# The first shift and scale, and the four open groups, by steps of 4, 4, 4, 2 and 2 tiles of rows

## What was changed

The four quarters become five steps: three of four row tiles and two of two. A step of nk tiles takes nk * 128 columns of shift and as many of scale. The shared buffers of w_ada keep their 1 MB: in a step of two tiles, one buffer holds four row tiles of 256 + 256 columns in place of two row tiles of 512 + 512, so the step has four units in place of eight, and each row of a transfer has 256 numbers in place of 512. The weights of the open groups in the last two steps come in units of two row tiles. In the last two steps VectorE's and SyncE's orders are written out; TensorE's sum for the fifth step stands behind the products of the fourth.

```diff
@@ -68,6 +68,16 @@
 FFN_PARTS = [(0, 6), (6, 5)]
 
 
+STEPS = [(0, 4), (4, 4), (8, 4), (12, 2), (14, 2)]
+
+
+def ada_units(q):
+
+
+    n = [KD * nk // 8 for _, nk in STEPS]
+    return n[q], sum(n[:q])
+
+
 class Phase:
...
@@ -93,20 +103,19 @@
             self.mod_units += 1
 
         def weight_unit(g, k0, kt, cols):
-            nonlocal weight_units
             j = len(self.units)
             self.units.append((g, k0, min(KU, kt - k0), cols))
-            self.split_at.append(2 * weight_units)
-            weight_units += 1
+            self.split_at.append(len(self.halves))
             for h in range(0, min(KU, kt - k0), 2):
                 self.items.append((2 * j + h // 2, "half", len(self.halves)))
                 self.halves.append((g, j, h // 2, k0 + h))
 
-        if quarters:
-            for k0 in range(0, KD, KU):
-                for g, (kt, cols) in enumerate(groups):
-                    weight_unit(g, k0, kt, cols)
-            self.end = [len(self.halves) - 2 * (len(groups) - 1 - g) for g in range(len(groups))]
+        if steps:
+            for k0, nk in steps:
+                for g, (_, cols) in enumerate(groups):
+                    weight_unit(g, k0, k0 + nk, cols)
+            self.end = [len(self.halves) - steps[-1][1] // 2 * (len(groups) - 1 - g)
+                        for g in range(len(groups))]
             groups = []
         head = next((g for g, x in enumerate(groups) if x is not None), 0)
...
@@ -801,8 +810,7 @@
 
 
             ph = plan.first
-            for h in range(2):
-                idx = 2 * (len(ph.groups) * q + g) + h
+            for idx in range(*first_unit(q, g)):
                 _, slot, inc, m, _, _, _, ncol = ph.half(0, idx)
                 pe.wait_ge(split_lo, 8 + m + 1)
                 for kk in range(2):
@@ -833,74 +841,94 @@
 
         def ada_sum_pe(pe, q):
 
-            pe.wait_ge(sem("ada_used"), 4 + 8 * (q + 1))
+            n, first = ada_units(q)
+            nk = STEPS[q][1]
+            pe.wait_ge(sem("ada_used"), 4 + first + n)
             pe.wait_ge(bank_free[0], fill("ada", 0, q))
-            for n in range(8):
-                mm = pe.matmul(bank[:, 0, n:n + 1], ada_acc[:, q % 2, n // 4, (n % 4) * P:(n % 4 + 1) * P],
-                               ones[:, 0:1], start=(n == 0), stop=(n == 7), skip_group_check=True)
+            for c in range(2 * nk):
+                mm = pe.matmul(bank[:, 0, c:c + 1], ada_acc[:, q % 2, c // nk, (c % nk) * P:(c % nk + 1) * P],
+                               ones[:, 0:1], start=(c == 0), stop=(c == 2 * nk - 1), skip_group_check=True)
             mm.then_inc(bank_full[0], 1)
 
+        def ada_tiles(q, u):
+
+            nk = STEPS[q][1]
+            return ada_raw[:, u % 4].rearrange("p a b c -> p (a b c)").rearrange(
+                "p (k n c) -> p k n c", n=2, c=nk * P)
+
         def ada_dve(dve, q, u):
 
-            n = 8 * q + u
-            acc = ada_acc[:, q % 2]
-            dve.wait_ge(ada_full[u % 4], 32 * (2 * q + u // 4 + 1))
+            nk = STEPS[q][1]
+            rows_ = 8 // nk
+            n = ada_units(q)[1] + u
+            acc = ada_acc[:, q % 2, :, 0:nk * P]
+            dve.wait_ge(ada_full[u % 4], 32 * (n // 4 + 1))
             if u == 0 and q >= 2:
 
                 dve.wait_ge(bank_full[0], filled("ada", 0, q - 2))
-            for kk in range(2):
-                k = 2 * u + kk
+            for kk in range(rows_):
+                k = rows_ * u + kk
                 cc = cols[:, ROW["c"] + k:ROW["c"] + k + 1]
                 if k == 0:
-                    ins = nc.vector.tensor_scalar(acc, ada_raw[:, u % 4, kk], cc, None, ALU.mult)
+                    ins = nc.vector.tensor_scalar(acc, ada_tiles(q, u)[:, kk], cc, None, ALU.mult)
                 else:
                     if kk:
-                        dve.wait_ge(sem("ada_order"), n + 1)
+                        dve.wait_ge(sem("ada_order"), ADA_ORDER[0])
                     else:
                         dve.wait_ge(sem("ada_used"), 4 + n)
-                    ins = nc.vector.scalar_tensor_tensor(acc, ada_raw[:, u % 4, kk], cc, acc,
+                    ins = nc.vector.scalar_tensor_tensor(acc, ada_tiles(q, u)[:, kk], cc, acc,
                                                          ALU.mult, ALU.add)
-                ins.then_inc(sem("ada_used") if kk else sem("ada_order"), 1)
+                if kk < rows_ - 1:
+                    ins.then_inc(sem("ada_order"), 1)
+                    ADA_ORDER[0] += 1
+                else:
+                    ins.then_inc(sem("ada_used"), 1)
+
+        ADA_ORDER = [0]
 
         def first_h_dve(dve, chain, q):
 
+            k0, nk = STEPS[q]
+            part = slice(k0, k0 + nk)
             dve.wait_ge(bank_full[0], filled("ada", 0, q))
             nc.vector.tensor_tensor(
-                mod_cols[:, 0:2 * KD].rearrange("p (s k) -> p s k", s=2)[:, :, 4 * q:4 * q + 4],
-                bank[:, 0, 0:8].rearrange("p (s k) -> p s k", s=2),
-                bias_cols[:].rearrange("p (s k) -> p s k", s=2)[:, :, 4 * q:4 * q + 4],
+                mod_cols[:, 0:2 * KD].rearrange("p (s k) -> p s k", s=2)[:, :, part],
+                bank[:, 0, 0:2 * nk].rearrange("p (s k) -> p s k", s=2),
+                bias_cols[:].rearrange("p (s k) -> p s k", s=2)[:, :, part],
                 ALU.add).then_inc(bank_free[0], 1)
             dve.wait_ge(bank_free[0], emptied("ada", 0, q))
-            at = ROW["g_pre_mix"] + 4 * q
+            at = ROW["g_pre_mix"] + k0
             chain(nc.vector.scalar_tensor_tensor(
-                a_cols[:, 0, 4 * q:4 * q + 4], mod_cols[:, KD + 4 * q:KD + 4 * q + 4], 1.0,
-                cols[:, at:at + 4], ALU.add, ALU.mult))
+                a_cols[:, 0, part], mod_cols[:, KD + k0:KD + k0 + nk], 1.0,
+                cols[:, at:at + nk], ALU.add, ALU.mult))
             if q:
 
                 dve.wait_ge(sem("first_lo"), q)
             else:
                 for b in range(4):
                     dve.wait_ge(bank_free[b], emptied("norm0", b, 1))
-            for n in range(4):
-                f = 4 * q + n
+            for n in range(nk):
+                f = k0 + n
                 ins = nc.vector.tensor_scalar(tmp[:, n // 2, n % 2, :], x_t[:, f, :], a_cols[:, 0, f:f + 1],
                                               mod_cols[:, f:f + 1], ALU.mult, ALU.add)
             ins.then_inc(sem("first_scaled"), 1)
             dve.wait_ge(sem("first_scaled"), q + 1)
             dve.wait_ge(sem("first_hi"), q + 1)
-            nc.vector.tensor_tensor(h_lo[:, 4 * q:4 * q + 4, :], tmp[:].rearrange("p a b t -> p (a b) t"),
-                                    h_hi[:, 4 * q:4 * q + 4, :].bitcast(F32), ALU.subtract
+            nc.vector.tensor_tensor(h_lo[:, part, :], tmp[:].rearrange("p a b t -> p (a b) t")[:, 0:nk, :],
+                                    h_hi[:, part, :].bitcast(F32), ALU.subtract
                                     ).then_inc(sem("first_lo"), 1)
 
         def first_h_act(act, q):
+            k0, nk = STEPS[q]
             act.wait_ge(sem("first_scaled"), q + 1)
-            nc.scalar.activation(h_hi[:, 4 * q:4 * q + 4, :], tmp[:].rearrange("p a b t -> p (a b) t"),
+            nc.scalar.activation(h_hi[:, k0:k0 + nk, :], tmp[:].rearrange("p a b t -> p (a b) t")[:, 0:nk, :],
                                  ACT.Copy).then_inc(sem("first_hi"), 1)
 
         def first_unit(q, g):
 
-            at = 2 * (len(plan.first.groups) * q + g)
-            return at, at + 2
+            groups_ = len(plan.first.groups)
+            at = groups_ * STEPS[q][0] // 2 + g * STEPS[q][1] // 2
+            return at, at + STEPS[q][1] // 2
 
         def proj_products(pe, n):
 
@@ -1432,28 +1460,39 @@
             for i in range(N_FIRST):
                 sp.dma_start(*PARAMS[i]).then_inc(sem("params_first"), 16)
             def load_ada(q, u):
-                sp.wait_ge(sem("ada_used"), 8 * q + u + 1)
+                k0, nk = STEPS[q]
+                rows_ = 8 // nk
+                sp.wait_ge(sem("ada_used"), ada_units(q)[1] + u + 1)
                 for n in range(2):
-                    sp.dma_start(ada_raw[:, u % 4, :, n, :], cut(w_ada, 2 * u, 2, n * D + q * COLS, COLS)
+                    sp.dma_start(ada_tiles(q, u)[:, :, n, :],
+                                 cut(w_ada, rows_ * u, rows_, n * D + k0 * P, nk * P)
                                  ).then_inc(ada_full[u % 4], 16)
 
             def load_first(q, g):
                 ph = plan.first
                 j = len(ph.groups) * q + g
+                k0, nk = STEPS[q]
                 c0, ncol = (Q0, Q0 + COLS, KV0, QH0)[g], ph.units[j][3]
                 sp.wait_ge(split_lo, 2 * ph.unit_number(0, j) + 2)
-                sp.dma_start(raw[:, j % 4, :, 0:ncol], cut(W_in, q * KU, KU, c0, ncol)
+                sp.dma_start(raw[:, j % 4, 0:nk, 0:ncol], cut(W_in, k0, nk, c0, ncol)
                              ).then_inc(raw_full[j % 4], 16)
 
             for u in range(8):
```

(56 more changed lines are left out.)

## The program it belongs to

```python
mod = (c @ w_ada[l] + b_ada[l])[:, None, :]
shift1, scale1, gate1, shift2, scale2, gate2 = jnp.split(mod, N_MOD, axis=-1)
h = rmsnorm(x, g_pre_mix[l]) * (1.0 + scale1) + shift1
proj = h @ w_in[l]
q_a, k_a, v_a, q_h, f_h, i_h, g_h, gate_a, gate_h = jnp.split(proj, splits, axis=-1)
...
```

## Where the time went without the edit

| | |
|---|---|
| time, median of 3 runs | 2827.33 us (2825.21 to 2829.51) |
| time of the profiled execution | 2831.67 us |
| its span in the profile | 2829.9 us |
| granted TensorE clock, mean | 0.985 |
| TensorE busy | 2727.0 us (96%) |
| VectorE busy | 1814.3 us (64%) |
| ScalarE busy | 1295.2 us (46%) |
| DMA, mean over the span | 208 GB/s |

### One profiled run, no edit

One profiled execution on the slowest core, in us unless ns is written; L12 is line 12 of the kernel. 1 busy time (PEld: TensorE's weight loads), 2 busy tenths in 40 slices (PEclk: granted clock), 3 DMA queues, 4 the chain that ended last, 5 costly groups with the idle time before them and its releaser, 6 DMA issues.

```text
span 2829.9 us, 39076 instructions
## 1 busy us (share of the span) xinstructions
PE 2727.0 (96%) x14830; PEld 2345.8 (83%) x14830; DVE 1814.3 (64%) x2013; ACT 1295.2 (46%) x1556; POOL 292.9 (10%) x161
## 2 busy tenths in 40 slices
PE   4899999999989999999998999999999999999998
PEld 4798888788778888888886989878888888888887
DVE  7976779688965556655566443656666654666555
ACT  2256554344444444444444444534555533555454
POOL 3010121100001100000100000100123110131100
PEclk8899999999999999999999999999999999999999
DMA  9975646588935557755567552554555555555553
GB/s 362 357 246 201 223 150 222 208 312 297 344 133 180 189 196 252 252 179 192 179 234 256 164 179 93 178 167 164 187 188 190 193 193 190 186 189 193 193 179 133
DMA packets 299567, 588.66 MB, mean 208 GB/s; under 512 B 12330, under 2 KB 19486, under 8 KB 298558
## 3 DMA queue, kind: packets, MB, share of 16 engines
q1 hardware_dynamic: 295128, 578.03, 58.9%
q10 hardware_dynamic: 4326, 9.09, 0.9%
HBM read 584.98 MB, written 2.10 MB: 207 GB/s over the span
## 4 chain that ended last, share of the span: by engine, by line
PE 88%; DVE 7%; issue 2%; ACT 1%; DMA 1%; POOL 0%; SPq 0%; DVEq 0%; POOLq 0%; ACTq 0%
PE psum L778 13%; PE psum L782 13%; PE psum L780 13%; PE bank L967 12%; PE psum L967 11%; PE bank L970 6%; PE psum L970 6%; DVE ada_acc L861 3%; PE psum L789 2%; PE psum L793 2%; PE psum L791 2%; DVE w_lo L736 1%; DVE mod_acc L647 1%; PE bank L940 1%; PE bank L2524 1%
## 5 line engine op out<-in xcount | busy, mean ns | idle before, releaser
L736 DVE TENSOR_TENSOR w_lo<-raw,w_hi 128x1024 fp32r<-128x1024 f32 x920 | 1166.3, 1285 | 828.6 <-ACT w_hi L724 818.2
L724 ACT ACTIVATE w_hi<-raw 128x1024 fp32r<-128x1024 f32 x920 | 954.8, 1047 | 1270.2 <-PE psum L782 578.3
L967 PE MATMUL psum<-h_both,w_hi 128*128 128x512 f32 x1408 | 495.1, 396 | 0.7 <-DVE x L2304 0.7
L967 PE MATMUL bank<-h_both,w_hi 128*128 128x512 f32 x1408 | 493.8, 396 | 0.0
L970 PE MATMUL bank<-h_both,w_lo 128*128 128x256 f32 x1408 | 394.6, 280 | 0.0
L970 PE MATMUL psum<-h_both,w_lo 128*128 128x256 f32 x1408 | 394.5, 280 | 0.0
L778 PE MATMUL psum<-w_hi,h_both 128*128 128x512 f32 x880 | 347.4, 395 | 2.7 <-DVE w_lo L736 1.5
L782 PE MATMUL psum<-w_hi,h_both 128*128 128x512 f32 x880 | 343.2, 390 | 0.0
L780 PE MATMUL psum<-w_lo,h_both 128*128 128x512 f32 x880 | 343.1, 390 | 0.0
L967 PEld LDWEIGHTS psum<-h_both,w_hi 128*128 128x128 f32 x1408 | 264.4, 188 | 62.8 <-DVE x L2304 1.1
L967 PEld LDWEIGHTS bank<-h_both,w_hi 128*128 128x128 f32 x1408 | 264.3, 188 | 62.3
(11 more groups left out here) (345 smaller groups left out, 3178.0 us busy)
## 6 DMA issues: line engine op xcount, KB each, us to landing
raw<-in_w_in_dram SPq DMA_DIRECT2D x120, 1024.0 KB, 5.1
raw<-in_w_ffn_in_dram SPq DMA_DIRECT2D x88, 1024.0 KB, 4.9
raw<-in_w_ffn_up_dram SPq DMA_DIRECT2D x88, 1024.0 KB, 4.9
raw<-in_w_ada_dram SPq DMA_DIRECT2D x64, 1024.0 KB, 5.1
raw<-in_w_ffn_out_dram SPq DMA_DIRECT2D x44, 1024.0 KB, 5.1
raw<-in_w_ffn_down_dram SPq DMA_DIRECT2D x44, 1024.0 KB, 5.2
ada_raw<-in_w_ada_dram SPq DMA_DIRECT2D x64, 512.0 KB, 7.9
raw<-in_w_out_dram SPq DMA_DIRECT2D x32, 1024.0 KB, 5.2
```

What stands on the lines that cost most here:

```text
L724: nc.scalar.activation(w_hi[:, slot, :, 0:ncol], raw[:, rs, 2 * h:2 * h + 2, 0:ncol], ACT.Copy).then_inc(split_hi, inc)
L736: nc.vector.tensor_tensor(w_lo[:, slot, :, 0:ncol], raw[:, rs, 2 * h:2 * h + 2, 0:ncol], w_hi[:, slot, :, 0:ncol].bitcast(F32), ALU.subtra ...
L967: pe.matmul(region[:, f, :].rearrange("p (s t) -> p s t", s=2), w_hi[:, slot, kk, cols_], h_both[:, :, k, :], start=first, stop=False, ski ...
```

## Expected

VectorE, with DMA engines nearly as full, bounds the kernel up to about 134 us, then TensorE's tail; VectorE +14.2 us and tail 12.4 less sum to +1.8 us plus a little for transfers: 2829.5 us, range 2822 to 2838.

## Timing with the edit

About level: a run takes 0.18% more time than it did.

The median is 2830.65 us (2827.54 to 2837.78, 20 runs) against 2826.64 us before (2821.05 to 2829.51, 20 runs). The ratio is 1.0018 with a 95% interval of 1.0012 to 1.0024, so the change makes the kernel 5.1 us slower (3.4 to 6.8) by the ratio; the medians alone differ by 4.0 us. The profiled execution after took 2831.05 us. The one before took 2831.67 us, more than any of the 20 timed runs of before. The two spans therefore don't show the difference, and what follows compares stretches.

What follows compares the result with a forecast made beforehand.

Steps and rivals of the forecast that it cites:

- No measurable change: Whole kernel: expected outcome, 2829.5 us; chance 0.59 within 0.2%, 0.13 faster and 0.28 slower by over 0.2%.
- VectorE's longer part: VectorE up to its last sum of shift and scale: +14.2 us, from smaller operations and work moved ahead.
- The operations of 512 numbers: VectorE's last two steps: 0.80 us each, two steps of 16 costing 25 us against 20.2 for sixteen of 1024, +4.8.
- The work that moved ahead of the last sum: VectorE: two splits of step three (2.35 us), h of step four (2.7) and its four splits (4.4).
- TensorE's tail: TensorE's work after shift and scale are summed: from 30.4 us to about 18 us, 12.4 less.
- the rest of step four: First term of TensorE's tail: 1.5 us still to do of step four.
- sums: Term of TensorE's tail: column sums, 1.3 us.
- to the first product: Term of the tail ahead of the last products: first split, 1.2 us.
- products with the low clock: Last term of TensorE's tail: half of 19.6 us of products, with some 1.5 us lost to a low clock.
- The low clock was in the sum: TensorE's last products: some 1.5 us lost to a low clock after the wait, counted in the tail.
- a little: Unsized addition to +1.8 us, for transfers whose w_ada rows shrink from 2 KB to 1 KB on full DMA engines.
- The feared transfers: 1 KB rows cut the last 8.4 MB's DMA rate by a third: 11 us added, perhaps 8 showing, 2837 us.

## Afterwards

### Why the prediction was right in its range and short in its sum

The forecast was 2829.5 us with no measurable change likeliest, in a range of 2822 to 2838 us, and the kernel took 2830.65 us. The range held. "No measurable change" did not: the change costs 0.18% (0.12 to 0.24), 5.1 us, inside the 0.2% band but clear of the noise.

The main cause, as the traces show it, is that the change puts 12.05 us more work ahead of VectorE's last sum of shift and scale and takes only 10.35 us off what TensorE has to do behind it. The handover, the moment at which TensorE leaves the four open groups, comes 62.4 us after VectorE's first operation for step four; before the change it came 60.7 us after the matching operation of the last quarter. Part of this is a wait that the change opens: TensorE stands idle 4.25 us ahead of step five and starts the last step's products at a low clock, which costs 1.7 us. In the whole kernel, matmuls that only keep TensorE busy ahead of step five brought the time from 1.0019 of before (1.001 to 1.0028) to 1.0008 (0.9999 to 1.0016), and in the trace the handover from 62.6 to 61.0 us. With a shortened feed-forward and the waits ahead of both step four and step five filled, the changed kernel took 1977.95 us, and the kernel before, shortened alike and without added matmuls, 1978.3 us.

The low clock alone is not what sets the two kernels apart, since the kernel before has one at the same place in its work. Behind its wait of 2.69 us the granted clock was 0.71 between 130 and 140 us; its sums took 3.55 us, and 16 matmuls of 256 columns took 0.21 to 0.22 us from start to start in place of 0.12. By these rows it lost about 3 us (an estimate), more than the 1.7 us after the change. No run filled the wait of the kernel before. So the runs show that filling the wait makes up for more than half of what the change costs; they do not show that the two would stay level if the wait of the kernel before were filled as well.

Point by point:

- VectorE's longer part, forecast at +14.2 us, measured +12.05 us (30.3 to 42.4 us from its first operation to the last sum). The operations of 512 numbers cost less than forecast: 3.02 us from one group of four to what follows, so two steps take 23.6 us, 3.2 us more than the sixteen larger ones (20.4 us), not 4.8. (The forecast's 0.80 us for each of the 32 would be 25.6 us, not its 25.) The work that moved ahead of the last sum came out as forecast: two splits of step three 2.3 us, h of step four 2.5, four splits of it 4.0.
- TensorE's tail, forecast to fall from 30.4 to 18 us, fell to 20.0 us (145.58 to 165.59). The terms: the rest of step four took 2.5 us against a forecast 1.5, because its second group could start only at about 141 us, when VectorE had split its weights; sums 1.0 against 1.3; h 2.6 against 2.7; to the first product 1.6 against 1.2; products with the low clock 11.5 against 11.3; and 0.8 us to the first matmul behind the groups, 0.65 of it a wait, which the forecast lacked. ScalarE copies finished groups out before it rounds the next group's weights, and TensorE catches up with it there.
- The two misses nearly cancel: +12.05 - 10.35 = +1.7 us in the first pair of traces, against a forecast +1.8. The other traces of the changed stage without added matmuls give +1.9 to +2.2 us. That the sum came out right is in part luck: each of its two sides was about 2 us too large.
- The low clock was in the sum, at 1.5 us and without a row behind it, and measured 1.7: nine matmuls of 0.43 us start to start in place of 0.23. The Trainium skill, TensorE: Matmul & The Clock Gate, section "HAM oscillation — how this bites in real kernels", tells of pieces of matmul work that wait for their data and start throttled each time. The trace agrees: behind waits of 4.47 and 4.25 us the granted clock of the 10 us around was 0.83, and with the waits filled it was 1.00. The low level is half of the high one, 1.2 against 2.4 GHz.
- The step that failed is the last one, from the sum to the time: the forecast let +1.8 us and "a little" stand for the whole, and 5.1 us was measured. The traces place 1.7 to 2.2 us at the handover and about 3 us at the end (3.4 and 3.3 us in two traces with a shortened feed-forward, 2.8 us against a second trace of the kernel before; against its first trace, whose first long loop ran at the slow pace, nothing is left of it). With a shortened feed-forward the change still cost 3.4 to 7.6 us in time, so most of it is not made in the long loops. Followed along VectorE's operations, the lag of the shortened kernel is 2.3 us at 260 us, 2.6 at 320, 2.7 at 570 and 3.5 at 770, and then stays (2.2, 2.4, 2.5 and 3.2 in its second trace). The first of these steps lies at a stretch of low clock at about 311 us that the changed kernel has and the kernel before has not; at the second, two traces of the kernel before part by 1.8 us among themselves. Why the lag grows at 770 us, and whether the 2 us between 3 us and the measured 5.1 are real, stays open: traces of one kernel differ by 2.7 us at their end.
- The feared transfers did not show. With rows of 1 KB the rate between 120 and 130 us was 354 to 360 GB/s, in place of 376 to 389 in the traces of the kernel before, but VectorE waited for no transfer between 100 and 146 us; its only waits there were 2.0 us for ScalarE's rounding of h. The Trainium skill, DMA: Bandwidth & Descriptors, section "Specifications", asks for 512 B or more for the full rate, by which rows of 1 KB would cost nothing. The traces show 4 to 9% less in this stretch. It also holds other loads, so the rows are not shown to be the reason; it is off the path either way.

### What to carry to other kernels

A finer last step shortens the tail behind a producer only by what the producer isn't made to do ahead of it: count the moved work and the cost of smaller operations on the engine that feeds the tail before counting the tail. Here 10.4 us of tail cost 12.05 us of VectorE. A finer step also adds a place where TensorE runs dry, and the matmuls behind such a wait (2.7 to 4.5 us here) are to be priced at the low clock until the trace shows otherwise, in the kernel before as well as in the changed one. Keeping TensorE busy through the wait is a quick way to measure that price.

### What the runs showed that was not expected

- In the feed-forward loops TensorE holds one of two steady paces with no wait in sight: a matmul of 512 columns and one of 256 take together 346.7 ns or 353.3 ns from start to start at the same granted clock of 1.00. A loop of six column blocks differs by 5.2 us between the two, which loop is slow changes from execution to execution, and this is as large as the effect studied.
- Filling a wait with useless matmuls gave time back in step five (4.25 us of wait) and none in step four (4.6 us), where the next wait took it: of two low-clock stretches of like size, only the last one before the handover cost time.
- In four traces of the changed kernel without fillers, two of them with the shortened feed-forward, the clock was low at about 311 us, behind small matmuls and with no wait ahead of it (0.79 between 308 and 316 us in the first of them, 1.00 in the kernel before). In the traces of the kernel before and in both with fillers the same instructions ran at full clock and TensorE then waited 0.97 to 1.00 us for VectorE. For that reason the low clock there cost only 0.2 to 0.3 us. So the clock a piece of work meets depended on more than the work just ahead of it.
